# TensorE's order within an expert: gather, SwiGLU transposes and combine moved behind the up product

## The edit

On TensorE the gather and both halves of the combine move behind the up product: gather, SwiGLU transposes, combine, and then the down product. The SwiGLU transposes go into the gate's bank instead of the shared one. The gathered rows have one buffer instead of two. On VectorE the gate is multiplied by its sigmoid ahead of the up product, so that a clip and one fused step follow it. ScalarE's steps follow the new order, each with a semaphore of its own; the branch for experts with more than 64 rows is changed alike.

```diff
-        x_sel = view(feat_region, 0, 1024).rearrange("p (b k r) -> p b k r", b=2, k=KT)
+        x_sel = view(feat_region, 0, HALF).rearrange("p (k r) -> p k r", k=KT)
...
             with act.Fori(0, TURNS) as i:
                 for j in range(BODY):
-                    act.wait_ge(gather_done, i * BODY + (j + 2))
-                    nc.scalar.activation(x_sel[:, (j + 1) % 2], M_BANK[:, :].rearrange("p (k r) -> p k r", k=KT),
-                                         ACT.Copy).then_inc(misc_read, 1)
                     act.wait_ge(scatter_t_done, i * BODY + (j + 1))
                     nc.scalar.activation(scatter_t[:, j % 2], M_BANK[:, 0:S].rearrange("p (t n) -> p t n", t=NT),
-                                         ACT.Copy).then_inc(misc_read, 1)
+                                         ACT.Copy).then_inc(scatter_t_ready, 1)
                     act.wait_ge(gate_min_ready, i * BODY + (j + 1))
                     nc.scalar.activation(sig, gate_min, ACT.Sigmoid, scale=SWIGLU_ALPHA).then_inc(sig_ready, 1)
+                    act.wait_ge(gather_done, i * BODY + (j + 2))
+                    nc.scalar.activation(x_sel, M_BANK[:, :].rearrange("p (k r) -> p k r", k=KT),
+                                         ACT.Copy).then_inc(x_sel_ready, 1)
                     act.wait_ge(h_t_done, i * BODY + (j + 1))
-                    nc.scalar.activation(h_t, M_BANK[:, :].rearrange("p (c n) -> p c n", c=4), ACT.Copy) \
-                      .then_inc(misc_read, 1)
+                    nc.scalar.activation(h_t, G_BANK[:, :].rearrange("p (c n) -> p c n", c=4), ACT.Copy) \
+                      .then_inc(h_t_ready, 1)
...
+                    dve.wait_ge(sig_ready, i * BODY + (j + 1))
+                    chain(nc.vector.tensor_tensor(sig, sig, gate_min, ALU.mult), 1)
                     dve.wait_ge(up_done, i * BODY + (j + 1))
                     chain(nc.vector.tensor_scalar(up_c, U_BANK[:, :], SWIGLU_LIMIT, -SWIGLU_LIMIT,
-                                                  ALU.min, ALU.max), 1)
-                    dve.wait_ge(gate_min_ready, i * BODY + (j + 1))
-                    chain(nc.vector.scalar_tensor_tensor(out=up_c, in0=up_c, scalar=1.0, in1=gate_min,
-                                                         op0=ALU.add, op1=ALU.mult), 2)
-                    dve.wait_ge(sig_ready, i * BODY + (j + 1))
-                    nc.vector.tensor_tensor(h, up_c, sig, ALU.mult).then_inc(h_ready, 1)
+                                                  ALU.min, ALU.max), 2)
+                    nc.vector.scalar_tensor_tensor(out=h, in0=up_c, scalar=1.0, in1=sig,
+                                                   op0=ALU.add, op1=ALU.mult).then_inc(h_ready, 1)
...
+                    pe.wait_ge(x_sel_ready, i * BODY + (j + 1))
                     for k in range(2):
                         unit_landed(k)
-                        if k == 0:
-                            pe.wait_ge(misc_read, i * (3 * BODY) + (3 * j + 1))
-                        stream(G_BANK, lambda kt: x_sel[:, b, kt, :], tiles(k), 4 * k, k == 0, False) \
+                        stream(G_BANK, lambda kt: x_sel[:, kt, :], tiles(k), 4 * k, k == 0, False) \
                             .then_inc(pe_unit_used, 1)
-                        if k == 0:
-                            pe.wait_ge(picked, i * BODY + (j + 2))
-                            gather(1 - b).then_inc(gather_done, 1)
                     add_bias(G_BANK, b, 0).then_inc(gate_done, 1)
 
                     pe.wait_ge(scatter_ready, i * BODY + (j + 1))
-                    pe.wait_ge(misc_read, i * (3 * BODY) + (3 * j + 2))
                     transpose_scatter().then_inc(scatter_t_done, 1)
 
                     for k in range(2):
                         unit_landed(2 + k)
-                        stream(U_BANK, lambda kt: x_sel[:, b, kt, :], tiles(2 + k), 4 * k, k == 0, False) \
+                        stream(U_BANK, lambda kt: x_sel[:, kt, :], tiles(2 + k), 4 * k, k == 0, False) \
                             .then_inc(pe_unit_used, 1)
-                        if k == 0:
-                            pe.wait_ge(y_ready, i * BODY + (j + 1))
-                            combine(0, 1 - b, y, False)
                     add_bias(U_BANK, b, 1).then_inc(up_done, 1)
-                    combine(1, 1 - b, y, False)
+
+                    pe.wait_ge(scatter_t_ready, i * BODY + (j + 1))
+                    pe.wait_ge(picked, i * BODY + (j + 2))
+                    gather(1 - b).then_inc(gather_done, 1)
 
                     pe.wait_ge(h_ready, i * BODY + (j + 1))
-                    pe.wait_ge(misc_read, i * (3 * BODY) + (3 * j + 3))
                     transpose_hidden().then_inc(h_t_done, 1)
 
-                    pe.wait_ge(misc_read, i * (3 * BODY) + (3 * j + 4))
+                    pe.wait_ge(y_ready, i * BODY + (j + 1))
+                    for t in range(NT):
+                        combine(t, 1 - b, y, False)
+
+                    pe.wait_ge(h_t_ready, i * BODY + (j + 1))
                     for k in range(2):
                         unit_landed(4 + k)
                         stream(Y_BANK, hidden_t, tiles(4 + k), 4 * k, k == 0, k == 1) \
```

More of the change, by code:

```diff
@@ L344, in layer_kernel @@
         scatter_t_done = sem("scatter_t_done")
-        misc_read = sem("misc_read")
+        x_sel_ready = sem("x_sel_ready")
+        scatter_t_ready = sem("scatter_t_ready")
+        h_t_ready = sem("h_t_ready")
         gate_done, up_done = sem("gate_done"), sem("up_done")
@@ L623, in _ @@
             act.wait_ge(gather_done, 1)
-            nc.scalar.activation(x_sel[:, 0], M_BANK[:, :].rearrange("p (k r) -> p k r", k=KT), ACT.Copy) \
-              .then_inc(misc_read, 1)
+            nc.scalar.activation(x_sel, M_BANK[:, :].rearrange("p (k r) -> p k r", k=KT), ACT.Copy) \
+              .then_inc(x_sel_ready, 1)
             with act.Fori(0, TURNS) as i:
                 for j in range(BODY):
-                    act.wait_ge(gather_done, i * BODY + (j + 2))
-                    nc.scalar.activation(x_sel[:, (j + 1) % 2], M_BANK[:, :].rearrange("p (k r) -> p k r", k=KT),
-                                         ACT.Copy).then_inc(misc_read, 1)
                     act.wait_ge(scatter_t_done, i * BODY + (j + 1))
                     nc.scalar.activation(scatter_t[:, j % 2], M_BANK[:, 0:S].rearrange("p (t n) -> p t n", t=NT),
-                                         ACT.Copy).then_inc(misc_read, 1)
+                                         ACT.Copy).then_inc(scatter_t_ready, 1)
                     act.wait_ge(gate_min_ready, i * BODY + (j + 1))
                     nc.scalar.activation(sig, gate_min, ACT.Sigmoid, scale=SWIGLU_ALPHA).then_inc(sig_ready, 1)
+                    act.wait_ge(gather_done, i * BODY + (j + 2))
+                    nc.scalar.activation(x_sel, M_BANK[:, :].rearrange("p (k r) -> p k r", k=KT),
+                                         ACT.Copy).then_inc(x_sel_ready, 1)
                     act.wait_ge(h_t_done, i * BODY + (j + 1))
-                    nc.scalar.activation(h_t, M_BANK[:, :].rearrange("p (c n) -> p c n", c=4), ACT.Copy) \
-                      .then_inc(misc_read, 1)
+                    nc.scalar.activation(h_t, G_BANK[:, :].rearrange("p (c n) -> p c n", c=4), ACT.Copy) \
+                      .then_inc(h_t_ready, 1)
             act.wait_ge(most_ready, 1)
@@ L645, in _ @@
                         act.wait_ge(ovf_pe, e * (6 * CHUNKS) + (6 * n + 2))
-                        nc.scalar.activation(x_sel[:, 0], M_BANK[:, :].rearrange("p (k r) -> p k r", k=KT),
+                        nc.scalar.activation(x_sel, M_BANK[:, :].rearrange("p (k r) -> p k r", k=KT),
                                              ACT.Copy).then_inc(ovf_act, 1)
@@ L941, in _ @@
                                                       ALU.min, ALU.max))
-                        dve.wait_ge(ovf_dve, e * (4 * CHUNKS) + (4 * n + 2))
-                        chain(nc.vector.scalar_tensor_tensor(out=up_c, in0=up_c, scalar=1.0, in1=gate_min,
-                                                             op0=ALU.add, op1=ALU.mult))
                         dve.wait_ge(ovf_act, e * (4 * CHUNKS) + (4 * n + 3))
-                        nc.vector.tensor_tensor(h, up_c, sig, ALU.mult).then_inc(ovf_dve, 1)
+                        chain(nc.vector.tensor_tensor(sig, sig, gate_min, ALU.mult))
+                        nc.vector.scalar_tensor_tensor(out=h, in0=up_c, scalar=1.0, in1=sig,
+                                                       op0=ALU.add, op1=ALU.mult).then_inc(ovf_dve, 1)
                         dve.wait_ge(ovf_pe, e * (6 * CHUNKS) + (6 * n + 6))
@@ L1270, in transpose_hidden @@
                 for k in range(4):
-                    last = nc.tensor.transpose(M_BANK[:, k * P:(k + 1) * P], h[:, feature_cols(k)], ident)
+                    last = nc.tensor.transpose(G_BANK[:, k * P:(k + 1) * P], h[:, feature_cols(k)], ident)
                 return last
@@ L1365, in _ @@
```

(4 more changed lines are left out.)

## The computation

```python
def clamped_swiglu_expert(xb, wg, bg, wu, bu, wd, bd):
    g = xb @ wg + bg
    up = xb @ wu + bu
    g = jnp.minimum(g, SWIGLU_LIMIT)
    up = jnp.clip(up, -SWIGLU_LIMIT, SWIGLU_LIMIT)
    h = g * jax.nn.sigmoid(SWIGLU_ALPHA * g) * (up + 1.0)
    return h @ wd + bd
...
    ys = lax.map(expert_block, (xs, blk_exp)).reshape(P, D)
    out = jax.ops.segment_sum(ys.astype(jnp.float32) * row_w[:, None], row_tok,
                              num_segments=N + 1)[:N]
```

## Where the time went without the edit

| | before |
|---|---|
| median of 3 runs | 1262.95 us (1262.59 to 1267.22) |
| the profiled execution | 1264.48 us, its span 1262.7 us |
| TensorE matmuls (PE) | 1158.5 us busy, 92% of the span |
| VectorE (DVE) / ScalarE (ACT) | 317.8 us, 25% / 157.0 us, 12% |
| moved by DMA | 461.91 MB, mean 366 GB/s |
| highest of 40 slices | 428 GB/s |
| the chain that ended last | PE 86%, DVE 8%, ACT 2%, DMA 2% |

### One profiled run, no edit

The page is one execution under the profiler, slowest core; times in us unless marked ns, Lnnn a source line. Parts: engine busy times, 40 slices in busy tenths (PEclk is TensorE's granted clock), DMA queues, the critical chain, the costliest instruction groups (busy, mean ns, idle before and its releaser), DMA issues.

```text
span 1262.7 us, 15020 instructions
## 1 busy us (share of the span) xinstructions
PE 1158.5 (92%) x6351; PEld 525.3 (42%) x6351; DVE 317.8 (25%) x584; ACT 157.0 (12%) x261; POOL 23.0 (2%) x30
## 2 busy tenths in 40 slices
PE   4899999988999999999999999999999999999995
PEld 4786877643333333333333333333333333333331
DVE  5467543382111111111111111111111111111113
ACT  1101333032001100110110001001100110011100
POOL 0000400010000000000000000000000000000000
PEclk9999999988999999999999999999999999999998
DMA  9958748657899999999999999999999999999950
GB/s 319 381 174 319 265 174 324 246 215 273 345 392 411 409 425 425 420 418 425 426 416 417 423 428 420 419 423 425 413 424 420 420 415 425 421 424 418 424 237 35
DMA packets 58166, 461.91 MB, mean 366 GB/s; under 512 B 6518, under 2 KB 8182, under 8 KB 33434
## 3 DMA queue, kind: packets, MB, share of 16 engines
q1 hardware_dynamic: 53896, 458.32, 88.6%
q10 hardware_dynamic: 4242, 3.19, 0.9%
HBM read 460.44 MB, written 1.05 MB: 365 GB/s over the span
## 4 chain that ended last, share of the span: by engine, by line
PE 86%; DVE 8%; ACT 2%; DMA 2%; issue 1%; SPq 1%; DVEq 0%
PE bank L1251 57%; PE bank L1087 9%; PE bank L1236 5%; PE bank L1277 3%; DMA ring<-w_ada 2%; PE bank L1183 2%; PE bank L1271 2%; DVE acc_region L909 2%; DVE acc_region L906 2%; DVE feat_region L912 2%; PE bank L1169 2%; PE bank L1079 2%; ACT feat_region L637 2%; PE bank L1258 1%; PE bank L1243 1%
## 5 line engine op out<-in xcount | busy, mean ns | idle before, releaser
L1251 PE MATMUL bank<-ring,feat_region 128*64 128x512 f32 x3040 | 721.7, 626 | 23.8 <-ACT feat_region L637 23.0
L1251 PEld LDWEIGHTS bank<-ring,feat_region 128*64 128x64 f32 x3040 | 217.6, 143 | 452.3 <-issue 435.3
L1087 PE MATMUL bank<-feat_region,ring 128*128 128x256 f32 x512 | 114.9, 384 | 1.4 <-ACT feat_region L486 1.4
L1087 PEld LDWEIGHTS bank<-feat_region,ring 128*128 128x128 f32 x512 | 97.9, 192 | 19.3 <-issue 5.9
L914 DVE TENSOR_TENSOR gate_region<-bank,row_region 128x512 f32<-128x512 f32 x32 | 22.1, 692 | 318.7 <-PE bank L1251 318.7
L896 DVE TENSOR_SCALAR gate_region<-bank 128x512 f32<-128x512 f32 x32 | 22.1, 692 | 269.4 <-PE bank L1258 269.4
L906 DVE TENSOR_SCALAR acc_region<-bank 128x512 f32<-128x512 f32 x32 | 22.1, 691 | 221.5 <-PE bank L1258 221.5
L1277 PE MATMUL bank<-gate_region,ln_tok 64*128 64x512 f32 x264 | 74.2, 640 | 0.8 <-DVE gate_region L914 0.8
L629 ACT ACTIVATE feat_region<-bank 128x512 f32<-128x512 f32 x32 | 19.1, 597 | 418.1 <-PE bank L1236 418.1
L1236 PEld LDWEIGHTS bank<-row_region,gate_region 128*128 128x128 bf16 x1584 | 56.3, 118 | 26.3 <-issue 26.0
L1271 PE MATMUL bank<-const,feat_region 128*128 128x128 f32 x128 | 23.9, 309 | 39.8 <-DVE feat_region L912 39.8
(11 more groups left out here) (190 smaller groups left out, 541.5 us busy)
## 6 DMA issues: line engine op xcount, KB each, us to landing
ring<-w_gate SPq DMA_DIRECT2D x64, 2048.0 KB, 9.8
ring<-w_down SPq DMA_DIRECT2D x64, 2048.0 KB, 12.7
ring<-w_up SPq DMA_DIRECT2D x62, 2048.0 KB, 12.1
ring<-w_ada SPq DMA_DIRECT2D x12, 2048.0 KB, 15.8
ring<-w_in SPq DMA_DIRECT2D x9, 2048.0 KB, 11.7
ring<-w_o SPq DMA_DIRECT2D x2, 2048.0 KB, 9.9
ring<-w_pool_out SPq DMA_DIRECT2D x1, 2048.0 KB, 9.9
row_region<-w_up SPq DMA_DIRECT2D x1, 1536.0 KB, 9.7
```

The source lines that it names most:

```text
L1087: last = nc.tensor.matmul(dst[:, q * S:(q + 1) * S], w[:, k, f * P:(f + 1) * P], u_t[:, k, :], start=k == 0, stop=k == KT - 1)
L1251: last = nc.tensor.matmul(dst[hf * CAP:(hf + 1) * CAP, :], lhs(k0 + k), tiles[k][:, hf * HALF:(hf + 1) * HALF], start=first and k == 0, st ...
```

## A guess before measuring

The prediction took the changed kernel to be bounded by DMA: 15 us from the higher transfer rate and 23 us from using up the loads' lead, together 38 us, giving 1225 us, range 1207 to 1245.

## On the chip

Run time went down by 3.5%.

| | before | after |
|---|---|---|
| median | 1263.19 us (1262.59 to 1267.22) | 1220.12 us (1218.95 to 1220.92) |
| ratio to before | | 0.9652, 95% interval 0.9630 to 0.9674 |
| span of the profiled execution | 1262.7 us | 1219.1 us |
| mean granted clock of TensorE | 0.957 | 0.989 |
| TensorE (PE) matmuls busy | 1158.5 us | 1111.9 us |

What follows compares the result with a forecast made beforehand.

Steps and rivals of the forecast that it cites:

- The prediction's path: In the expert loop, the gather covers VectorE's two steps (1.40 us), the combine ScalarE's copy; TensorE runs without gaps, DMA bounds.
- TensorE's sum: TensorE's work per expert: six unit streams of 3.58 us, bias, transposes, gather and combine; 26.9 us against 29.9 on average.
- The bound by transfers: Weight loads in the expert loop: 12.58 MB an expert at 428 GB/s takes 29.4 us, limiting TensorE's saving.
- The rate's gain: Weight loads across 32 experts: 428 instead of 421 GB/s saves about 0.5 us an expert, 15 us in all.
- The lead's gain: End of the loop: TensorE ends some 28 us behind the last transfer; all but about 5 us goes, 23 us.
- The low clock: Three unit streams after the gap: 12.22 us instead of 10.74 at granted clock 0.55 initially; presumably gone without gaps.
- The way to slower: Gather waits for a copy or pick, covers nothing; second combine exposed: 12 us more, 1275 us; chance of slower 0.04.

## Afterwards

### Why the prediction came out as it did

**The main cause.** Before, TensorE stood idle twice in each expert, for VectorE's SwiGLU steps and for ScalarE's copy, and in 21 of the 28 experts counted its granted clock then fell, so that the next three unit streams took 12.05 to 12.22 us instead of 10.52. TensorE's timeline before shows the two idle stretches (in brackets), 1.25 and 0.69 us with 0.75 us of transposes between them:

```profile
760.40 0.74 PE L1271 MATMUL bank<-const,feat_region 128*128 128x128 f32 x4 [1.25 <-DVE feat_region L912]
761.83 4.49 PE L1251 MATMUL bank<-ring,feat_region 128*64 128x512 f32 x12 [0.69 <-ACT feat_region L637]
```

The chain before shows the streams behind them in the next three experts, two at a low and one at the full clock (pieces left out):

```profile
792.13 12.22 PE bank L1251 x48
...
822.50 10.52 PE bank L1251 x48
...
851.17 12.06 PE bank L1251 x48
```

In 0.75 of the experts 1.5 to 1.7 us makes 1.2 to 1.3 us an expert, some 40 us in 32. The change closes both stretches and the clock stays at 1.00. With useless matmuls in the two stretches instead, and every step of before left in its place, the kernel already took 1226.17 us, against 1264.20 for the kernel before beside it: 38 us of the 43. From there on the transfers set the end: at 429 GB/s an expert's weights need 29.36 us. With a quarter of each weight unit's load left out and TensorE's work the same, the changed kernel took 1140.47 us, 80 us less, while the kernel before did not get faster at all (1265.94 us).

**The prediction's path.** It let the gather cover VectorE's two steps and the combine cover ScalarE's copy, so that TensorE would run without gaps, and then held the time to what the transfers allow. Both came true: from 300 to 1180 us TensorE's only waits are for loads.

**TensorE's sum, put at 26.9 us an expert without gaps.** It was 25.96 us. The six streams, which now follow each other with less between them, took 13.88 us for four and 7.02 for two, where six times 3.58 had been put down; that makes 0.6 us. Transposes and combine took 0.35 us less. At full loads this error could not show, because the loads need longer than either figure.

**The bound by transfers, put at 29.4 us an expert at 428 GB/s.** It held: 29.36 us. That TensorE's saving of 4 us an expert could not all be had was right for the reason given.

**The rate's gain, put at 15 us** for moving the same bytes at 428 instead of 421 GB/s. It was 19 us, and this is the term that was mis-sized. Between 380 and 1200 us, 820 us at 421 GB/s are 806.6 us at 428, so 13.4 us come from there. The rest lies earlier, which the prediction left out: the ring fills at 428 instead of 369 GB/s from 310 to 330 us, where TensorE is busy for 20.00 instead of 18.14 us, and at 382 instead of 338 from 330 to 360. That is 2.5 MB earlier, or 5.8 us.

**The lead's gain, put at 23 us.** Before, a unit landed long before it was used, so that TensorE ended well behind the last transfer; the prediction let a faster TensorE use up all but 5 us of that. It was 24 us: TensorE ended 31.6 us behind the last transfer before, and 7 us behind it after.

**The low clock.** The prediction had the granted clock of 0.55 in the trace, but put it beside the gap as one part of its price, "presumably" gone. It is about a third of what TensorE saves, 1.3 of 3.9 us an expert, but at full loads it is nearly all that can be had, since without it TensorE already needs less than the transfers. The prediction did not ask whether the whole change was needed, and it was not. VectorE's part alone, two steps behind the up product instead of three, took 1223.25 us, and TensorE's new order alone 1222.72 us, both with ratios whose intervals overlap that of the full change. With the lighter loads, which lift the bound, the rest shows: there VectorE's part alone took 1205.32 us, 64.9 us more than the full change.

**The way to slower.** The prediction's rival was that the gather would wait for a copy or a pick. In the trace after no such wait appears; the gather follows the up product's bias directly (361.45 + 0.22 = 361.67 us).

What stays open: why 7 of 28 experts kept the clock. They are not scattered. It is every fourth expert, the second of each turn of the loop of four, and the idle time there was no shorter: 1.25 and 0.76 us before the streams at 822.50 us. So the length of the idle stretches alone does not decide it in this kernel, and no run tells what does.

### What to carry to other kernels

Price an idle stretch of TensorE with what the granted clock does behind it: here 1.9 us of idle time cost up to 1.7 us more in the streams that followed. Before a gain is summed over a loop, ask which resource will bind next, and how long it needs by itself. Here kernels whose TensorE needs 25.96, 27.9 and 28.5 us an expert ended within about 6 us of each other (1220.12, 1223.25 and 1226.17 us), because the loads need 29.36. A ring whose loads land long before they are used holds a second gain, its lead, that is paid out once when the consumer becomes the faster side: 24 of the 43 us here.

### What was not expected of the hardware

A DMA share of 1.00 did not mean that the transfers were the bound. It read 1.00 at 421 GB/s in the kernel before, where a quarter less data changed nothing, and 1.01 at 429 GB/s after, where a quarter less gave 80 us. With VectorE's part alone and the lighter loads it read 0.90 at 337 GB/s. The rate hardly told the two apart either. The time from a unit's issue to its landing did: 12.1 us before, 35.2 us after. The Trainium skill ("Perfetto Trace Analysis", section "Identifying the Most-Contended Engine") says that occupancy misleads for DMA because there are 16 engines; the shares of 1.00 and 1.01 here agree with it.

The clock fell after idle stretches of 1.25 and 0.69 us around 0.75 us of transposes. With 0.52 and 0.69 us around the same transposes, in the kernel with VectorE's part alone, the window from 300 to 1200 us has a mean of 1.00. In the kernel before it stood at 0.50 from 763.40 to 765.00 us, in the streams behind such a stretch, and at 1.00 from 768 to 789.87 us. The Trainium skill ("TensorE: Matmul & The Clock Gate", Part 1) describes a cold state at 1.2 GHz and a warm one at 2.4 GHz; the trace agrees, as 0.50 and 1.00 are these two levels.
